# Decay rows of the paged cache loaded in four parts per group, and three stores of the input stage issued by ScalarE

## What was changed

The decay rows of a group are loaded in four parts of 1024 keys each, 16 loads of 32 KB per part. Part 0 of the first group is issued at once, the later parts each after a count of scored steps; part 0 of the second group waits for the first two probability copies and for 28 of the first group's 32 value steps. The small loads for the new tokens come after the four parts. VectorE waits for a part before the first addition that uses it. In the input stage, the stores of the prompt's values (2 MB) and of the decay rows of both groups (512 KB each) are issued on ScalarE's queue, the values first, and no longer on SyncE's.

```diff
 (input stage, SyncE)
             sp.dma_start(io["v_sample"][0].rearrange("b s h d -> (b s) (h d)"), vtok[0:NS, NT, :]).then_inc(sh.v_stored, 16)
-            for g in range(NG):
-                sp.wait_ge(e["excl_ready"], H * (g + 1))
-                sp.dma_start(sh.ex_s[g], run[:, g, :, :]).then_inc(sh.decay_stored, 16)
             sp.wait_ge(e["tok_copied"], 2)
...
-            sp.dma_start(io["v_prompt"][0, 0].rearrange("(t p) h d -> p t (h d)", p=P), vtok[:, 0:NT, :]).then_inc(sh.out_stored, 16)
             sp.wait_ge(e["first_stored"], 48)
 (input stage, ScalarE, after its last work)
+            act.wait_ge(e["v_copied"], NT + 1)
+            act.dma_start(io["v_prompt"][0, 0].rearrange("(t p) h d -> p t (h d)", p=P), vtok[:, 0:NT, :]).then_inc(sh.out_stored, 16)
+            for g in range(NG):
+                act.wait_ge(e["excl_ready"], H * (g + 1))
+                act.dma_start(sh.ex_s[g], run[:, g, :, :]).then_inc(sh.decay_stored, 16)
 (attention stage, GpSimd)
-            def load_bias(g):
+            def load_bias(g, c):
                 if g:
-                    pool.wait_ge(e["pc_made"], NI * g)
+                    pool.wait_ge(e["pc_made"], NI * (g - 1) + (c + 1) * NI // NPART)
+                if g and c == 0:
+                    pool.wait_ge(e["values_done"], KSTEPS * g - GRP)
+                if c:
+                    pool.wait_ge(e["qk_done"], (KSTEPS + 1) * g + (c * NI // NPART - 1) * GRP)
+                n0 = c * NPAGES // NPART
+                for b in range(GRP):
+                    for q in range(SD):
+                        row = GRP * q + b
+                        pool.dma_start(lg[row::GRP * SD, c * WP:(c + 1) * WP].rearrange("h (n k) -> h n k", k=PAGE),
+                                       sh.ex_s[g, b * NPAGES + n0:b * NPAGES + n0 + NPAGES // NPART].rearrange("n h k -> h n k"))\
+                            .then_inc(bias_in[c], 16)
+
+            def load_new_bias(g):
+                if g:
                     pool.wait_ge(e["pn_made"], g)
                 for b in range(GRP):
                     for q in range(SD):
                         row = GRP * q + b
-                        pool.dma_start(lg[row::GRP * SD, 0:L].rearrange("h (n k) -> h n k", k=PAGE),
-                                     sh.ex_s[g, b * NPAGES:(b + 1) * NPAGES].rearrange("n h k -> h n k")).then_inc(sh.bias_loaded, 16)
                         pool.dma_start(lg[row::GRP * SD, L:L + SD], sh.cum_s[1, g, :, SD * b:SD * b + SD]).then_inc(sh.bias_loaded, 16)
...
             for g in range(NG):
-                load_bias(g)
+                for c in range(NPART):
+                    load_bias(g, c)
+                load_new_bias(g)
 (attention stage, VectorE)
             def add(g, i):
                 dve.wait_ge(e["qk_done"], (KSTEPS + 1) * g + GRP * i + GRP)
+                if i % (NI // NPART) == 0:
+                    dve.wait_ge(bias_in[i // (NI // NPART)], 16 * GRP * SD * (g + 1))
                 if i == 0:
-                    dve.wait_ge(sh.bias_loaded, 32 * GRP * SD * (g + 1))
                     dve.wait_ge(e["cnew_loaded"], 16 * NG)
...
             def add_new(g):
                 new = lg[:, L:L + SD]
                 dve.wait_ge(e["qk_done"], (KSTEPS + 1) * (g + 1))
+                dve.wait_ge(sh.bias_loaded, 16 * GRP * SD * (g + 1))
```

More of the change, by code:

```diff
@@ L777, in attention @@
         x_copied = [s.sem(f"x{i}_copied") for i in range(2)]
+        NPART = 4
+        WP = L // NPART
+        bias_in = sh.bias_in
         block = s.block()
@@ L2799, in program @@
         sh.s_s = nc.dram_tensor("score_rows", (NT + 1, P, 2 * PH * P), F32, kind="Internal").ap()
-        sh.bias_loaded = s.sem("bias_loaded")
+        sh.bias_loaded, sh.bias_in = s.sem("bias_loaded"), [s.sem(f"bias_part_loaded{c}") for c in range(4)]
         sh.k_stored = [s.sem(f"k_stored{b}") for b in range(2)]
```

## The computation

```python
def fox_sample(q, k, v, logf, cache_k, cache_v, cache_lf, page_table):   # 8 sequences, 4 new tokens, 4096 past
    kp = cache_k[page_table].reshape(Bd, L, H, Dh)
    vp = cache_v[page_table].reshape(Bd, L, H, Dh)
    lfp = cache_lf[page_table].reshape(Bd, L, H).astype(F32)
    excl = lax.cumsum(lfp, axis=1, reverse=True) - lfp                    # the decay rows
    cnew_t = jnp.swapaxes(jnp.cumsum(logf, axis=1), 1, 2)
    s_past = jnp.einsum('bqhd,bkhd->bhqk', q, kp).astype(F32) * scale
    s_past = s_past + jnp.swapaxes(excl, 1, 2)[:, :, None, :] + cnew_t[..., :, None]
    ...
    p = jax.nn.softmax(jnp.concatenate([s_past, s_new], axis=-1), axis=-1)
    o = einsum('bhqk,bkhd->bqhd', p[..., :L], vp) + einsum('bhqk,bkhd->bqhd', p[..., L:], v)
```

## Where the time went without the edit

| | |
|---|---|
| time, median of three runs | 4092.92 us |
| the profiled execution: its time, its span | 4105.23 us, 4103.2 us |
| PE, DVE, ACT, POOL busy over the span | 2562.9, 2392.9, 734.1, 2203.6 us |
| granted TensorE clock, mean | 0.781 |
| 330 to 366 us: PE busy, DVE busy | 19.46 of 36 us, 4.90 of 36 us |
| 400 to 450 us: PE busy, granted clock, DMA | 49.45 of 50 us, 1.00, 251 GB/s |
| 600 to 640 us: PE busy, granted clock, DMA | 27.55 of 40 us, 0.54, 193 GB/s |
| 325 to 370 us: DMA packets, MB, mean rate | 6689, 11.02 MB, 245 GB/s |
| 325 to 370 us: median from issue to landing, key page, decay row load | 11.2 us, 10.1 us |

### Profiler output for the unedited kernel

One profiled execution on the slowest core, in us unless ns is written; L12 is line 12 of the kernel. 1 busy time (PEld: TensorE's weight loads), 2 busy tenths in 40 slices (PEclk: granted clock), 3 DMA queues, 4 the chain that ended last, 5 costly groups with the idle time before them and its releaser, 6 DMA issues.

```text
span 4103.2 us, 41906 instructions
## 1 busy us (share of the span) xinstructions
PE 2562.9 (62%) x12645; PEld 1312.9 (32%) x12645; DVE 2392.9 (58%) x7811; ACT 734.1 (18%) x1325; POOL 2203.6 (54%) x2290
## 2 busy tenths in 40 slices
PE   5996989889978885748773354434343443443357
PEld 5994646548644441214431011101010110110012
DVE  3113565633686666766565766767677676666731
ACT  3104525421121111111111111111110111110101
POOL 2222010014247666666665767676677677767774
PEclk9998988889999996869986666666565655665678
DMA  4238697684699999999999999999999999999996
GB/s 137 53 90 241 197 331 229 197 309 139 222 361 394 395 401 407 394 403 403 400 408 386 408 392 409 392 409 384 409 396 409 405 391 408 396 395 406 407 378 255
DMA packets 521869, 1389.63 MB, mean 339 GB/s; under 512 B 54511, under 2 KB 167464, under 8 KB 521638
## 3 DMA queue, kind: packets, MB, share of 16 engines
q0 software_dynamic: 308000, 1112.72, 69.0%
q1 hardware_dynamic: 205198, 265.98, 20.1%
q10 hardware_dynamic: 8448, 8.26, 0.6%
HBM read 1351.31 MB, written 35.85 MB: 338 GB/s over the span
## 4 chain that ended last, share of the span: by engine, by line
DMA 28%; POOL 18%; PE 10%; issue 9%; DVE 7%; ACT 0%; DVEq 0%; SPq 0%; POOLq 0%; ACTq 0%
DMA mix_U<-in_exp_u,mix_idx 14%; DMA mix_V<-in_exp_v,exp_idxT 13%; POOL mix_V L2116 9%; POOL mix_U L2094 9%; PE exp_ps_y L2284 5%; DVE mix_U L2630 3%; PE exp_ps_w L2317 2%; DVE mix_picked L1326 1%; PE exp_ps_w L2147 1%; PE exp_ps_y L2147 1%; PE exp_ps_w L2330 1%; DMA mix_query_w<-in_w_pq 0%; DVE mix_si L1290 0%; DVE mix_sv L1287 0%; PE exp_ps_w L2188 0%
## 5 line engine op out<-in xcount | busy, mean ns | idle before, releaser
L2630 DVE CUSTOM_DVE_ANT_0 mix_U<-exp_ps_x,mix_U 128x1024 f32<-128x1024 f32 x1056 | 1264.3, 1222 | 841.0 <-DMA mix_U<-in_exp_u,mix_idx 834.0
L2284 PE MATMUL exp_ps_y<-mix_V,exp_spread 128*32 128x512 f32 x4032 | 804.4, 939 | 1307.9 <-DMA mix_V<-in_exp_v,exp_idxT 1304.2
L2116 POOL DMA_INDIRECT mix_V<-in_exp_v,exp_idxT x1024 | 971.6, 949 | 518.4 <-issue 272.3
L2094 POOL DMA_INDIRECT mix_U<-in_exp_u,mix_idx x1048 | 993.8, 948 | 430.0 <-issue 240.2
L2284 PEld LDWEIGHTS exp_ps_y<-mix_V,exp_spread 128*32 128x32 f32 x4032 | 158.8, 145 | 1851.9 <-issue 1850.3
L2500 ACT ACTIVATE exp_ge<-mix_tv,mix_ntv 128x16 f32<-128x16 f32 x66 | 20.3, 307 | 1452.6 <-DVE mix_ti L1320 1451.9
L1326 DVE SCALAR_TENSOR_TENSOR mix_picked<-mix_iota,mix_tif,mix_cidx 128x70 f32<-128x70 f32 x1056 | 230.2, 288 | 2.3
L2188 PE MATMUL exp_ps_w<-exp_late_u,exp_late_w 128*128 128x336 f32 x496 | 154.7, 467 | 25.9 <-issue 17.8
L434 PE MATMUL inproj_ps_b<-inproj_x_high,inproj_w_high 128*128 128x352 f32 x480 | 156.5, 326 | 17.8 <-POOL inproj_w_low L415 17.8
L884 PE MATMUL att_ps_x<-all_ident,heads_pages 128*128 128x128 f32 x1024 | 144.4, 286 | 30.5 <-DMA heads_pages<-in_cache_k 16.3
L1047 ACT ACTIVATE att_kT<-att_ps_x 128x512 f32<-128x512 f32 x256 | 139.8, 598 | 130.0 <-PE att_ps_x L884 130.0
(11 more groups left out here) (346 smaller groups left out, 3841.7 us busy)
## 6 DMA issues: line engine op xcount, KB each, us to landing
heads_pages<-in_cache_k SPq DMA_DIRECT2D x256, 256.0 KB, 3.8
heads_pages<-in_cache_v SPq DMA_DIRECT2D x256, 256.0 KB, 4.6
mix_U<-in_exp_u,mix_idx POOLq DMA_INDIRECT x1056, 9.6
mix_V<-in_exp_v,exp_idxT POOLq DMA_INDIRECT x1024, 9.3
inproj_w<-in_w_in SPq DMA_DIRECT2D x20, 512.0 KB, 4.5
first_gate_w<-in_w_in SPq DMA_DIRECT2D x16, 512.0 KB, 5.5
mix_query_w<-in_w_pq SPq DMA_DIRECT2D x8, 1024.0 KB, 14.6
exp_late_w<-in_w_in SPq DMA_DIRECT2D x16, 512.0 KB, 21.3
```

The lines of the kernel that those rows point to most:

```text
L2094: pool.indirect_dma_start(U[:, r % NU, :], None, io["exp_u"][0], bass.IndirectOffsetOnAxis(idx[:, tile_of(n) % 2, h * TOPK + k:h * TOPK + ...
L2116: pool.indirect_dma_start(ring[:, at, :], None, io["exp_v"][0], bass.IndirectOffsetOnAxis(idxT[:, s % 2, col:col + 1], 0))\
L2284: x = pe.matmul(yb[f][g * NS:(g + 1) * NS, :], diagonal[:, g, m, :], ring[:, at, f * 512:(f + 1) * 512], start=first, stop=final, skip_gro ...
L2630: dve.tensor_tensor_reduce(out=row, in0=xb[:, :], in1=row, scale=1.0, scalar=0.0, op0=ALU.mult, op1=ALU.add, accum_out=dots[:, n % 2, k:k ...
```

## Measured

The edit saved 0.62% of the run time.

The changed kernel takes 4072.05 us, the median of six runs (4066.07 to 4078.87); the kernel before took 4096.51 us in six runs (4089.32 to 4105.14). The ratio is 0.9938, with a 95% interval of 0.9926 to 0.995, or 24.5 us less (20 to 30).

What follows compares the result with a forecast made beforehand. TensorE was taken as nearly always busy between the attention stage's start and the seam, with late decay rows and pages costing time at those two places. Savings of 13 + 2 + 5 = 20 us gave 4073 us, range 4062 to 4086.

Steps and rivals of the forecast that it cites:

- The two places: Attention stage's start (327 to 367 us) and seam between groups (600 to 640 us), where the change was said to act.
- VectorE would not wait for a later part of the decay rows: Later parts issued four slots of about 7 us ahead, against some 11 us of issue and 10 us to land.
- 13 us at the start: Attention stage's start: VectorE's first addition 13 us earlier, between 11 us of decay-row wait and 14.7 us of page waits.
- 2 us of earlier beginning: End of the input stage: SyncE, without three issues (1.09 us, and two together 1.07 us), ends about 2 us sooner.
- 5 us at the seam: Seam between groups: a quarter of the decay-row bytes remains, saving 5 of 11 us of TensorE's value-page waits.
- strongest way to no gain: Between start and seam: later 512-byte pieces delay key pages and a part is missed, six times 4 us, giving 4097 us.

## Looking back

### Why the time came out as predicted, and where the steps did not

The forecast was 4073 us and the measured time 4072.05 us (4066.07 to 4078.87), against 4096.51 us before. The two places, the start of the attention stage and the seam between its two groups of sequences, were right. So was that VectorE would not wait for a later part of the decay rows: its waits for them are gone. Of the three terms, 13 us at the start, 2 us of earlier beginning and 5 us at the seam, none was right in size, and one had the wrong sign. That the number came out within 1 us is luck: the errors cancelled in part, and the sum of 20 us, against a gain of 24.5 (20 to 30), was taken off a median of three runs that lies 3.6 us under the median of six.

**The main cause.** Loading the decay rows in loads of 32 KB in place of 128 KB, with VectorE waiting for a quarter of them only, makes the whole gain: it shortens the start of the stage by 21.8 us in its own time and the seam by 15.0. With the stores put back and the loads in parts kept, the kernel took 4069.16 us against 4098.57 before (ratio 0.9928, 0.9903 to 0.9953), 29.4 us less. With the three stores moved and nothing else, it took 4107.55 us (ratio 1.0024, 1.0012 to 1.0037), 9 us more than before. About half of the gain is at the stage's start and half at the seam: with the second group alone loaded whole again it took 4087.36 us, 15.3 us more than the changed kernel and 11.2 less than the kernel before (4098.57 beside it). At the seam the size of the loads alone does it, since VectorE waited for no decay rows there before either. At the start no run separates the smaller loads from the waiting by parts. That the waiting by parts is needed there can be argued: with all 64 loads issued behind each other the last was issued at about 371 us, while the first addition came at 350.2.

**"SyncE ends the input stage about 2 us sooner": wrong sign.** I took the durations of three issues off SyncE and did not ask what ScalarE's 2 MB store would do to the twelve page loads that SyncE issues at that moment. These took 13.38 us in place of 6.80 (13.33 with the stores moved alone, 6.93 with the loads in parts alone; no run separates the 2 MB store from the two of 512 KB behind it), and the stage ended 5.8 us later by the clock, 4.6 us after allowing for the 1.1 us by which the page loads of this execution began late already. The Trainium skill, "DMA: Bandwidth & Descriptors", section "Issuing engines are not separate DMA queues", says that transfers started by different engines run on the same 16 DMA engines and interleave. The trace agrees: between 340 and 350 us of the kernel before, SyncE's page loads took 73.1% of the 16 engines' time and GpSimd's decay rows 34.2%. The runs show a further price: the issues of the engine that had nothing moved, SyncE's, took twice as long.

**"The first addition comes 13 us earlier": mis-sized.** It came 16.0 us earlier by the clock and 21.8 us earlier in its stage (39.8 to 18.0 us). I let 11 us of VectorE's wait of 25.94 be the decay rows' own and the rest the key pages', and held the 2 MB store to be part of what kept the pages back. The first part was sound: with the stores moved and the decay rows whole, TensorE waited 9.5 us for VectorE, which had only loads to wait for, after its last page wait. The second was not: with the 2 MB store left in its old place and the rows in parts, no key page was waited for at all. The decay rows were behind both waits.

**"A quarter of the bytes remains there; 5 of 11 us": wrong reason, and mis-sized.** The forecast took the bytes of decay rows before the seam to be the cost. The interval between the two groups' maxima, below "the interval", fell by 15.0 us (285.2 to 270.2). Bytes do not decide: with all four parts of each group issued at once the interval was 269.2 us and the time 4078.77 us (ratio to the kernel before 0.9948, 0.9932 to 0.9964, which overlaps the changed kernel's 0.9926 to 0.995). I also read the times of these loads wrongly: they are not issued between 599 and 619 us, but 13 of the 16 between 583.6 and 599 us, and the last three from 615.75 us on. I counted two of TensorE's waits for value pages, 11 us, where there were 15.4. And I priced the waits alone. They shrank by 9.4 us (15.4 to 6.0), less than the 15.0. TensorE was busy for only 2.81 of the 10 us from 600, and its granted clock was at 0.50 of full speed, the 1.2 GHz level, until after 630 us; after the change it left that level before 610. So the work behind the waits ran slowly too, and for longer: a group of eight value matmuls took 1.94 us there and 1.09 us at the full clock.

**What in the whole loads slows the others.** While they ran in the kernel before, the transfer engines were full but moved 204 to 223 GB/s; beside loads of 32 KB, 275 to 324 GB/s. The rate does not tell the whole of it: with the small loads behind the large ones 247, 227 and 292 GB/s moved in the three stretches of 10 us from 570 us, and the seam was no shorter. Three runs changed a property of the 128 KB loads of the second group, with the rest as in the changed kernel. With these loads as they were, each followed by a small one, the interval was 283.4 us; with the small loads behind them all, 285.0; in pairs, with up to 13 of their packets under way in place of 8, 285.1; with the small loads behind and one large load every 2.97 us, 278.7; in loads of 32 KB, 270.2. So neither the small loads nor the order is the cause, and pace is at most about 0.4 of it (6.3 of 14.8 us) and perhaps nothing, since kernels without whole loads differ among themselves by 5.5 us (269.2 to 274.7). What is left points to the size or shape of one load: at the slow pace, which brings fewer bytes per time than the loads of 32 KB do, the kernel took 4083.55 us (ratio 0.9961, 0.9946 to 0.9976), against 4072.05 (0.9938, 0.9926 to 0.995). The two intervals still touch, so this last step is likely and not settled. Why a load of eight rows with 32 pieces of 512 bytes each slows page packets more than one of eight rows with 8 pieces stays open; the 2 MB of a group travel in 512 packets of 4096 bytes in either form. The Trainium skill, "DMA: Bandwidth & Descriptors", section "Rules for kernel authors", advises coalescing small transfers, since under 64 KB one pays mostly overhead. Here the measurement decides against it. The overhead is there, as 64 loads of 32 KB take GpSimd 35.2 us to issue, where 16 of 128 KB took 10.44. But GpSimd has nothing else to do there, and the kernel is 15.3 us slower with the second group's rows in large loads.

**What the traces do not settle.** They show 30.8 us up to the end of attention, the timed runs 24.5 (20 to 30). The rest of the kernel took 3210.7 us in the one trace and 3206.7 in the other, and timed runs of one kernel lie 13 to 16 us apart. In the same way, the trace with only the stores moved shows about 4 of its 9 us.

**The forecast's strongest way to no gain,** later parts in small pieces that delay key pages in the stretches between the two places, did not come: up to the first group's maximum 15.3 of the start's 16.0 us were kept.

### What to carry to other kernels

When a burst of transfers meets a consumer that lives from hand to mouth, look at the bytes moved per time while the transfer engines are full, not at the bytes alone: a rate that falls by about half at a full share (here from about 400 GB/s to 204 to 223) points to the load that should be cut smaller. Cut it first and let the consumer wait for its own part; holds that time the parts were not shown to be needed here. Before moving a large store to another engine's queue, look at what is issued beside it, and try the two changes apart: here the one was worth 29 us and the other cost 9.

### What the runs showed of the hardware that was not expected

- Sixteen loads of 128 KB at one per 1.2 us went with a total of 204 to 223 GB/s with the engines full; 64 loads of 32 KB, issued behind each other at about half the bytes per time, went with 283 to 324 GB/s. A MB of pages took 88 us of engine time beside the first and 52 us beside the second.
- With one such load every 2.97 us the total swung between over 400 and about 140 to 240 GB/s, about 2 us at a time.
- Twelve page loads took SyncE 13.38 us to issue while a 2 MB store and two of 512 KB were issued on ScalarE's queue, 6.80 us otherwise.
- GpSimd stopped for 16.59 us between its 13th and 14th large load of the second group, with no wait of the program there, and for 15.61 us at the same place with only the stores moved. The size of the loads alone does not bring this about: with the first group in parts and the second in whole loads, all 16 went out without a stop, as did 64 loads of 32 KB in 35.2 us. What it depends on stays open.

```profile
615.75 0.69 POOL L850 DMA_DIRECT2D att_logits<-decay_rows  x1 [16.59 <-issue]
```
